# S5 tables on VectorE and a new order of jobs in the S5 stage of a hybrid layer

## The chip, the cores and the metric

The kernel runs on one core of a Trainium2 chip. Five instruction streams run side by side on it and meet only at semaphores: TensorE (PE, matrix products and transposes; PEld is its weight load), VectorE (DVE), ScalarE (ACT), GpSimd (POOL) and SyncE (SP), which here only issues DMAs. The metric is the device time of one execution in microseconds. Before the change it is 669.65 us, the median of three runs (669.63 to 670.72).

## The reference

One layer of a hybrid model over 512 tokens of width 1024, in float32. What matters here is the first of its mixers:

```python
hn = rms_norm(h, norm_mix); proj = hn @ w_in          # u (512), q, k, v (512 each)
# S5: 32 groups of 16 channels, 64 complex states each, A diagonal
bu = einsum('btgc,gnc->btgn', u, B_bar)               # complex
s  = scan over t of  s[t] = A_bar * s[t-1] + bu[t]
y  = einsum('gcn,btgn->btgc', C, s).real + d_skip * u
y  = gelu(y); y_ssm = y * sigmoid(y @ w_glu + b_glu)
y_att = moba_attention(rms(q), rms(k), v)             # 8 heads of 64
h = h + concat(rms(y_ssm), rms(y_att)) @ w_out
h = h + memory_cross_attention(h, mem);  h = h + conv_ffn(h)
```

## The kernel before

All matrix products are float32 made of three reduced products (lines 510 to 512): each operand is split into a high part, written by ScalarE (split_hi, line 483), and a low part, written by VectorE (split_lo, line 496). Weights come in chunks of 1 MB (load_chunk, line 466), issued by SyncE or ScalarE; a chunk holds two units and unit u's place is used again by unit u+4. Units 4 to 7 belong to q, 8 to 11 to k, 12 to 15 to v, 16 to 23 to the memory's keys and values. TensorE takes a unit once its low part is there: 24 products, six for each of the four token tiles (proj, proj_tile, line 1993). A chunk is not loaded before both splits of the chunk that had its place are done.

The S5 stage lies in the first 130 us and shares these engines with the projections. The sequence is cut into 64 chunks of L = 8 steps, the 32 groups into four quarters of 8. For each quarter q:

- Two tables are made from powers of A_bar: w1p (states from inputs, 128x512 twice) and ca (outputs from states, 128x576 twice). `table` (line 860) makes one with five operations, three products and two sums; GpSimd makes all eight tables, in the order w1p 0, ca 0, the power for mem, w1p 1, ca 1, w1p 2, ca 2, w1p 3, ca 3, the power for k.
- TensorE transposes w1p (weights_in, line 2047), and makes the inner kernels from ca (kernels_in, line 2056). ScalarE copies both out of PSUM (lines 1053, 1060), and SyncE spreads the kernels into a block Toeplitz matrix with eight DMAs (t_load, line 655).
- TensorE makes the chunk inputs (states_in, line 2069) from u, which has been written to DRAM and read back in another layout (u_write, u_read, lines 644, 649).
- VectorE runs the recurrence over the 64 chunks (scan, line 1568): it rotates with cos and sin tables (`turns`, line 1490, in four steps; ScalarE then takes two sines), scans, and rotates back into zb.
- TensorE makes the outputs (outputs, line 2083) from the Toeplitz matrix and zb. They go out through ScalarE (y_out), SyncE (y_write, y_back) and VectorE (skip_in, line 1600).

Ahead of that, u = hn @ w_in is made for all 512 channels in four PSUM banks, while x is still being normalised: u_pass, line 2019. The root of x (`root`, line 1402) is one factor per token. TensorE spreads it over partitions (token_factors, line 2008, into bank xb); ScalarE copies that to xbc, and VectorE's u_evac (line 1540) multiplies each of the four banks by it on the way to uT. token_factors stands between the second and the third bank's last products of u. The q and k rows go through head_event (sums of squares, line 1419), a root, and head_rows (the scaling, line 1436), and are then transposed by TensorE (head_transposes, line 2108).

Every engine's order is written out by hand; nothing is rearranged at run time. An instruction that waits stops all that stands behind it on its engine. A bank is filled by TensorE when its last reader has freed it. `link` makes one instruction wait for the one ahead of it on the same engine.

Of the kernel before, what the change touches and what calls it, by code (L numbers as in the profile page):

```python
# [103 lines left out]
def layer(nc, A, out):  # L104
# [9 lines left out]
    with ctx:  # L114
# [98 lines left out]
        piece_in = [sem(f"piece_in{i}") for i in range(len(PIECES))]  # L213
        k_hi, u_hi, u_lo, x0_in = sem("k_hi"), sem("u_hi"), sem("u_lo"), sem("x0_in")
# [402 lines left out]
        def _(sync):  # L617
# [26 lines left out]
            def u_write(q):  # L644
                after_drain(sync, f"u{q}")
                sync.dma_start(scr_u[q * 128:(q + 1) * 128].rearrange("p i k -> p (i k)"), uT[:, q, :])\
                    .then_inc(su_out if q else su0_out, 16)
# [122 lines left out]
        def _(pool):  # L770
# [88 lines left out]

            def table(q, n, v, v_sum, v_dif, o, sign):  # L860
# [3 lines left out]
                t1, t2 = view(ptmp[:, 0, :], QP, n, CG), view(ptmp[:, 1, :], QP, n, CG)  # L864
                by_power = [a[:, g0:g0 + QP, 0:n].unsqueeze(3).to_broadcast(shape) for a in (ps, pw[:, 0], pw[:, 1])]
# [7 lines left out]
            def w1p_table(q):  # L873
                o = [view(w1p[q][:, i, :], QP, L, CG) for i in range(2)]
                table(q, L, bb[:, 0], bc[:, 0], bc[:, 1], o, ALU.add).then_inc(w1p_ready, 1)
                pool.wait_ge(w1p_ready, q + 1)

            def ca_table(q):
                if q >= 2:
                    after_drain(pool, f"yo{q - 2}")  # L880
                o = [view(ca[:, q % 2, i, :], QP, L + 1, CG) for i in range(2)]
                table(q, L + 1, cmat[:, 0], bc[:, 2], cmat[:, 2], o, ALU.subtract).then_inc(ca_ready, 1)
                pool.wait_ge(ca_ready, q + 1)

            nc.gpsimd.tensor_tensor(ps[:, :, :], pw[:, 0], pw[:, 1], ALU.add).then_inc(sums_ok, 1)
            pool.wait_ge(sums_ok, 3)
            w1p_table(0)
            pool.wait_ge(c_in, 16)
            nc.gpsimd.tensor_tensor(bc[:, 2], cmat[:, 0], cmat[:, 1], ALU.add)
            sub(cmat[:, 2], cmat[:, 0], cmat[:, 1]).then_inc(sums_ok, 1)  # L890
            pool.wait_ge(sums_ok, 4)
            ca_table(0)
            pow_event(EVN["mem"])
            pool.wait_ge(sq_done, TT + MT)
            w1p_table(1)
            pool.wait_ge(ph_ready, 1)
            ca_table(1)
            w1p_table(2)
            ca_table(2)
            read(pool, "w1r0")  # L900
            read(pool, "w1i0")
            w1p_table(3)
            ca_table(3)
# [80 lines left out]
        def _(act):  # L984
# [56 lines left out]
            steps_first = lambda a: a.rearrange("p (i k) -> p i k", i=L)  # L1041
            drained(A_(steps_first(xbc), by_step(read(act, "xb")[:, :]), ACT.Copy), "xb")
# [75 lines left out]
            after_drain(act, "u3")  # L1118
            rows("q", qk)
            split_hi(act, 10)  # L1120
            inv_root("q")
# [3 lines left out]
            weights_in(1)  # L1125
            kernels_in(1)
# [7 lines left out]
            y_out(1)  # L1134
            rows("k", qk, (0, 1))
            split_hi(act, 14)
            weights_in(2)
            rows("k", qk, (2, 3))
            kernels_in(2)
# [3 lines left out]
            for i in range(4):  # L1143
                m_hi(i)
# [228 lines left out]
        def _(dve):  # L1373
# [116 lines left out]
            def turns(step):  # L1490
# [4 lines left out]
                if step == 1:  # L1495
                    link(tt(tc, ta, tb, ALU.add))
                    link(V.tensor_scalar_add(tc, tc, MAGIC))
                if step == 2:
# [37 lines left out]
            turns(0)  # L1536
            root("x", xr_ready)
            split_lo(dve, U_Q)

            def u_evac(m):  # L1540

                by_step = lambda a: a.rearrange("p (k i) -> p i k", i=L)
                steps_first = lambda a: a.rearrange("p (i k) -> p i k", i=L)
# [5 lines left out]
            for m in range(4):  # L1549
                u_evac(m)  # L1550
# [971 lines left out]
```

## Time and profile before

| | |
|---|---|
| median of three runs | 669.65 us |
| the profiled execution | 670.81 us, of which the profiled span is 668.8 us |
| TensorE busy, granted clock over the span | 98%, 0.997 of full |
| VectorE, ScalarE, GpSimd busy | 73%, 51%, 26% |
| DMA | 106.99 MB, mean 160 GB/s |

The span begins with the first and ends with the last instruction on the chip. A timeline merges neighbouring instructions of one line and form: "x4" with 2.50 means four instructions that take 2.50 us together; the start of the next row tells their pitch. In brackets stands the idle time ahead of a row and who ended it. A granted clock of 1.00 is 2.4 GHz, 0.50 is 1.2 GHz.

### The profile page before, as it was taken

How to read it: one execution, taken by the hardware profiler on the slowest of the kernel's cores; microseconds unless marked ns; L12 is line 12 of the kernel's file. 1: busy time of each engine (PE TensorE's matmuls, PEld its weight loads, DVE VectorE, ACT ScalarE, POOL GpSimd, SP SyncE). 2: the span in 40 equal slices, each digit the busy share in tenths (PEclk: the TensorE clock that was granted, in tenths of full speed). 3: DMA queues.
4: the chain of work that ended last, by engine and by line, in shares of the span. 5: the costliest groups of instructions: out<-in, count | busy, mean ns of one | idle time of the engine just before them, and what ended most of it. 6: DMA issues, size and time to landing. Idle time of an engine off the chain costs nothing.

```text
span 668.8 us, 10548 instructions
## 1 busy us (share of the span) xinstructions
PE 656.2 (98%) x3914; PEld 542.1 (81%) x3914; DVE 487.2 (73%) x801; ACT 340.6 (51%) x587; POOL 172.5 (26%) x177
## 2 busy tenths in 40 slices
PE   8899999999999999999999999999999999999997
PEld 7688778877888788887998888888888888888886
DVE  5998998578766665557697666666656687868967
ACT  6538564766745464764354333334334345554662
POOL 4998992223220102330000111011110121100000
PEclk9999999999999999999999999999999999999999
DMA  8868515666120404030357555564566446655663
GB/s 296 309 206 130 167 44 145 177 185 221 64 66 1 158 2 188 4 124 0 127 189 249 199 182 188 192 225 151 186 222 218 151 170 223 211 189 140 182 196 125
DMA packets 67737, 106.99 MB, mean 160 GB/s; under 512 B 15792, under 2 KB 40496, under 8 KB 66288
## 3 DMA queue, kind: packets, MB, share of 16 engines
q1 hardware_dynamic: 64528, 100.17, 45.9%
q10 hardware_dynamic: 3168, 6.29, 2.9%
q8 instruction: 24, 0.39, 0.2%
q14 instruction: 17, 0.14, 0.1%
HBM read 89.54 MB, written 15.73 MB: 157 GB/s over the span
## 4 chain that ended last, share of the span: by engine, by line
PE 80%; DVE 11%; ACT 3%; SPq 2%; DMA 2%; issue 1%; POOL 1%; ACTq 0%; DVEq 0%
PE pb L510 23%; PE pb L512 23%; PE pb L511 23%; PE pb L1962 6%; PE pb L1965 4%; DVE F L1384 3%; DVE wring L500 2%; ACT F L993 1%; DMA raw<-in_w_in 1%; SPq L664 1%; DMA F<-scr_y 1%; DVE F L1390 1%; DVE pb L1384 1%; DVE sq L1432 1%; DVE wring L1384 1%
## 5 line engine op out<-in xcount | busy, mean ns | idle before, releaser
L510 PE MATMUL pb<-xs,wring 128*128 128x512 f32 (+1 forms) x400 | 149.6, 374 | 0.7 <-POOL xs L911 0.7
L512 PE MATMUL pb<-xs,wring 128*128 128x512 f32 (+1 forms) x400 | 148.9, 372 | 0.0
L511 PE MATMUL pb<-xs,wring 128*128 128x512 f32 (+1 forms) x400 | 148.9, 372 | 0.0
L1390 DVE SCALAR_TENSOR_TENSOR F<-pb,cols,F 128x511 f32<-128x511 f32 x88 | 65.9, 748 | 71.6 <-ACT F L993 69.7
L500 DVE TENSOR_TENSOR wring<-raw,wring 128x1024 fp32r<-128x1024 f32 x70 | 93.4, 1336 | 8.0 <-ACT wring L489 7.9
L510 PE MATMUL pb<-wring,xs 128*128 128x512 f32 x240 | 98.5, 411 | 0.3 <-DVE wring L503 0.3
L993 ACT ACTIVATE F<-pb,cols 128x512 f32<-128x512 f32 x50 | 38.2, 767 | 115.3 <-PE pb L512 115.2
L512 PE MATMUL pb<-wring,xs 128*128 128x512 f32 x240 | 93.9, 391 | 0.0
L511 PE MATMUL pb<-wring,xs 128*128 128x512 f32 x240 | 93.7, 390 | 0.0
L510 PEld LDWEIGHTS pb<-xs,wring 128*128 128x128 f32 x400 | 75.3, 188 | 14.1 <-issue 1.3
L512 PEld LDWEIGHTS pb<-xs,wring 128*128 128x128 f32 x400 | 75.3, 188 | 13.2
L511 PEld LDWEIGHTS pb<-xs,wring 128*128 128x128 f32 x400 | 75.4, 188 | 13.0
L489 ACT ACTIVATE wring<-raw 128x1024 fp32r<-128x1024 f32 x74 | 77.7, 1054 | 9.3 <-DMA raw<-in_x_wkv 3.2
L510 PE MATMUL pb<-wring,bs 128*128 128x512 f32 x170 | 68.8, 404 | 0.8 <-DVE wring L1384 0.5
L805 POOL TENSOR_TENSOR F<-F 128x256 f32<-128x256 f32 x28 | 23.0, 821 | 172.8 <-DVE F L1384 171.4
L512 PE MATMUL pb<-wring,bs 128*128 128x512 f32 x170 | 66.4, 390 | 0.0
L511 PE MATMUL pb<-wring,bs 128*128 128x512 f32 x170 | 66.3, 390 | 0.0
L1962 PE MATMUL pb<-F 128*64 128x64 f32 (+6 forms) x1056 | 57.6, 256 | 2.4 <-DVE F L1384 0.9
L993 ACT ACTIVATE F<-pb 16x128 f32<-16x128 f32 (+4 forms) x77 | 28.5, 383 | 59.0 <-PE pb L1965 50.2
L1962 PEld LDWEIGHTS pb<-F 128*64 128x64 f32 (+4 forms) x1056 | 45.4, 143 | 14.2 <-issue 12.3
L510 PEld LDWEIGHTS pb<-wring,xs 128*128 128x128 f32 x240 | 45.1, 188 | 11.0 <-DVE wring L503 1.4
L512 PEld LDWEIGHTS pb<-wring,xs 128*128 128x128 f32 x240 | 45.0, 188 | 9.9
(152 smaller groups left out, 1011.1 us busy)
## 6 DMA issues: line engine op xcount, KB each, us to landing
raw<-in_ffn_w_up SPq DMA_DIRECT2D x22, 1024.0 KB, 5.3
F<-in_ffn_w_down SPq DMA_DIRECT2D x11, 1024.0 KB, 4.9
scr_w<-F SPq DMA_DIRECT2D x11, 1024.0 KB, 3.9
F<-in_x SPq DMA_DIRECT2D x8, 512.0 KB, 8.6
raw<-in_w_in ACTq DMA_DIRECT2D x4, 1024.0 KB, 6.3
raw<-in_w_out SPq DMA_DIRECT2D x4, 1024.0 KB, 4.9
raw<-scr_w SPq DMA_DIRECT2D x8, 512.0 KB, 3.8
raw<-scr_w SPq DMA_DIRECT2D x15, 256.0 KB, 4.7
```

The lines of the kernel that those rows point to most:

```text
L489: ins = nc.scalar.activation(w_unit(u, 0), raw_unit(u), ACT.Copy)
L500: ins = nc.vector.tensor_tensor(w_unit(u, 1), raw_unit(u), w_unit(u, 0).bitcast(f32), ALU.subtract)
L510: nc.tensor.matmul(ps, lh, rh, start=first, stop=False)
L511: nc.tensor.matmul(ps, lh, rl_, start=False, stop=False)
L512: return nc.tensor.matmul(ps, ll, rh, start=False, stop=last)
L664: sync.dma_start(toep[d * CG:(d + 1) * CG, :, (L - 1 - d) * CG:], kt[0:CG, :, 0:(d + 1) * CG]).then_inc(t_in[q], 16)
L805: return nc.gpsimd.tensor_tensor(o, a, b, ALU.subtract)
L993: return nc.scalar.activation(o, i, f, **k)
L1384: return V.tensor_tensor(o, a, b, op)
L1390: return V.scalar_tensor_tensor(out=o, in0=a, scalar=s1, in1=b, op0=o1, op1=o2)
L1962: return nc.tensor.matmul(o, l, r, start=start, stop=stop)
L1965: return nc.tensor.transpose(o, i, ident[0:i.shape[0], 0:i.shape[0]])
```

## The change

GpSimd keeps the sums and the two tables of quarter 3. The tables of quarters 0 to 2 go to VectorE, which has a `table` of its own. ScalarE copies the four banks of u to uT as soon as each is filled, and VectorE's u_scale multiplies uT in place once xbc is there; u_ready replaces the bank's release as the signal for u_write. On TensorE the token factors go behind the first q tile, kernels_in(1) behind the tiles of unit 9, the q transposes from unit 10 to unit 11, outputs(1) behind unit 11, and kernels_in(2) behind the third tile of unit 12. On ScalarE the root of q goes behind weights_in(1), y_out(1) behind two k rows and a split, and m_hi ahead of kernels_in(2). On VectorE nearly every job from the root of x to scan(2) has a new place. In `turns` the rounding addition goes from step 1 to step 2.

```diff
         piece_in = [sem(f"piece_in{i}") for i in range(len(PIECES))]
+        u_ready = sem("u_ready")
         k_hi, u_hi, u_lo, x0_in = sem("k_hi"), sem("u_hi"), sem("u_lo"), sem("x0_in")
...
             def u_write(q):
-                after_drain(sync, f"u{q}")
+                sync.wait_ge(u_ready, q + 1)
                 sync.dma_start(scr_u[q * 128:(q + 1) * 128].rearrange("p i k -> p (i k)"), uT[:, q, :])\
...
+            nc.gpsimd.tensor_tensor(ps[:, :, :], pw[:, 0], pw[:, 1], ALU.add).then_inc(sums_ok, 1)
+            pool.wait_ge(c_in, 16)
+            nc.gpsimd.tensor_tensor(bc[:, 2], cmat[:, 0], cmat[:, 1], ALU.add)
+            sub(cmat[:, 2], cmat[:, 0], cmat[:, 1]).then_inc(sums_ok, 1)
+            pow_event(EVN["mem"])
+
             def table(q, n, v, v_sum, v_dif, o, sign):
...
                 t1, t2 = view(ptmp[:, 0, :], QP, n, CG), view(ptmp[:, 1, :], QP, n, CG)
+                o = [view(a, QP, n, CG) for a in o]
                 by_power = [a[:, g0:g0 + QP, 0:n].unsqueeze(3).to_broadcast(shape) for a in (ps, pw[:, 0], pw[:, 1])]
...
-            def w1p_table(q):
-                o = [view(w1p[q][:, i, :], QP, L, CG) for i in range(2)]
-                table(q, L, bb[:, 0], bc[:, 0], bc[:, 1], o, ALU.add).then_inc(w1p_ready, 1)
-                pool.wait_ge(w1p_ready, q + 1)
-
-            def ca_table(q):
-                if q >= 2:
-                    after_drain(pool, f"yo{q - 2}")
-                o = [view(ca[:, q % 2, i, :], QP, L + 1, CG) for i in range(2)]
-                table(q, L + 1, cmat[:, 0], bc[:, 2], cmat[:, 2], o, ALU.subtract).then_inc(ca_ready, 1)
-                pool.wait_ge(ca_ready, q + 1)
-
-            nc.gpsimd.tensor_tensor(ps[:, :, :], pw[:, 0], pw[:, 1], ALU.add).then_inc(sums_ok, 1)
-            pool.wait_ge(sums_ok, 3)
-            w1p_table(0)
-            pool.wait_ge(c_in, 16)
-            nc.gpsimd.tensor_tensor(bc[:, 2], cmat[:, 0], cmat[:, 1], ALU.add)
-            sub(cmat[:, 2], cmat[:, 0], cmat[:, 1]).then_inc(sums_ok, 1)
             pool.wait_ge(sums_ok, 4)
-            ca_table(0)
-            pow_event(EVN["mem"])
-            pool.wait_ge(sq_done, TT + MT)
-            w1p_table(1)
-            pool.wait_ge(ph_ready, 1)
-            ca_table(1)
-            w1p_table(2)
-            ca_table(2)
             read(pool, "w1r0")
             read(pool, "w1i0")
-            w1p_table(3)
-            ca_table(3)
+            pool.wait_ge(w1p_ready, 3)
+            table(3, L, bb[:, 0], bc[:, 0], bc[:, 1], [w1p[3][:, i, :] for i in range(2)], ALU.add).then_inc(w1p_ready, 1)
+            pool.wait_ge(w1p_ready, 4)
+            pool.wait_ge(ca_ready, 3)
+            after_drain(pool, "yo1")
+            table(3, L + 1, cmat[:, 0], bc[:, 2], cmat[:, 2], [ca[:, 1, i, :] for i in range(2)], ALU.subtract)\
+                .then_inc(ca_ready, 1)
             pow_event(EVN["k"])
...
             steps_first = lambda a: a.rearrange("p (i k) -> p i k", i=L)
+            for m in range(4):
+                drained(A_(steps_first(uT[:, m, :]), by_step(read(act, f"u{m}")[:, :]), ACT.Copy), f"u{m}")
             drained(A_(steps_first(xbc), by_step(read(act, "xb")[:, :]), ACT.Copy), "xb")
...
             split_hi(act, 9)
-            after_drain(act, "u3")
+            act.wait_ge(u_ready, 4)
             rows("q", qk)
             split_hi(act, 10)
-            inv_root("q")
             split_hi(act, 11)
...
             weights_in(1)
+            inv_root("q")
             kernels_in(1)
...
                 qt_evac(t)
-            y_out(1)
             rows("k", qk, (0, 1))
             split_hi(act, 14)
+            y_out(1)
             weights_in(2)
             rows("k", qk, (2, 3))
+            for i in range(4):
+                m_hi(i)
             kernels_in(2)
...
             split_hi(act, 16)
-            for i in range(4):
-                m_hi(i)
             split_hi(act, 17)
...
                     link(tt(tc, ta, tb, ALU.add))
+                if step == 2:
                     link(V.tensor_scalar_add(tc, tc, MAGIC))
-                if step == 2:
                     link(stt(tc, tc, MAGIC, ta, ALU.subtract, ALU.subtract))
...
             dve.wait_ge(pw_ready, 1)
-            turns(0)
+            split_lo(dve, U_Q)
+            split_lo(dve, U_Q + 1)
             root("x", xr_ready)
-            split_lo(dve, U_Q)
-
-            def u_evac(m):
-
-                by_step = lambda a: a.rearrange("p (k i) -> p i k", i=L)
-                steps_first = lambda a: a.rearrange("p (i k) -> p i k", i=L)
-                p = read(dve, f"u{m}")
+
+            def table(q, n, v, v_sum, v_dif, o, sign):
+
+                g0 = q * QP
+                shape = [128, QP, n, CG]
+                t1, t2 = (ptmp[:, i, 0:QP * n * CG].rearrange("p (a b c) -> p a b c", a=QP, b=n) for i in range(2))
+                o = [a.rearrange("p (a b c) -> p a b c", a=QP, b=n) for a in o]
+                by_power = [a[:, g0:g0 + QP, 0:n].unsqueeze(3).to_broadcast(shape) for a in (ps, pw[:, 0], pw[:, 1])]
+                re, dif, both = (a[:, g0:g0 + QP, :].unsqueeze(2).to_broadcast(shape) for a in (v, v_dif, v_sum))
+                tt(t1, by_power[0], re, ALU.mult)
+                tt(o[1], by_power[1], dif, ALU.mult)
+                link(tt(t2, by_power[2], both, ALU.mult))
+                tt(o[0], t1, t2, ALU.subtract)
+                return tt(o[1], o[1], t1, sign)
+
+            def w1p_table(q):
+
+                if q == 0:
+                    dve.wait_ge(sums_ok, 3)
+                table(q, L, bb[:, 0], bc[:, 0], bc[:, 1], [w1p[q][:, i, :] for i in range(2)], ALU.add).then_inc(w1p_ready, 1)
+                dve.wait_ge(w1p_ready, q + 1)
+
+            def ca_table(q):
+
+                if q == 0:
+                    dve.wait_ge(sums_ok, 4)
+                if q == 2:
+                    after_drain(dve, "yo0")
+                    dve.wait_ge(w1p_ready, 4)
+                table(q, L + 1, cmat[:, 0], bc[:, 2], cmat[:, 2], [ca[:, q % 2, i, :] for i in range(2)], ALU.subtract)\
+                    .then_inc(ca_ready, 1)
+                dve.wait_ge(ca_ready, q + 1)
+
+            def u_scale(m):
+
+                after_drain(dve, f"u{m}")
                 if m == 0:
                     after_drain(dve, "xb")
-                drained(tt(steps_first(uT[:, m, :]), by_step(p[:, :]), steps_first(xbc), ALU.mult), f"u{m}")
-
-            for m in range(4):
-                u_evac(m)
+                tt(uT[:, m, :], uT[:, m, :], xbc, ALU.mult).then_inc(u_ready, 1)
+
+            turns(0)
             turns(1)
-            split_lo(dve, U_Q + 1)
+            u_scale(0)
+            w1p_table(0)
+            for m in range(1, 4):
+                u_scale(m)
             split_lo(dve, U_Q + 2)
             turns(2)
+            ca_table(0)
             split_lo(dve, U_Q + 3)
...
             split_lo(dve, 9)
+            w1p_table(1)
+            ca_table(1)
             head_event("q", qk, range(TT), H, "q")
             split_lo(dve, 10)
+            split_lo(dve, 11)
+            w1p_table(2)
             head_rows("q", qk, range(TT), H, HD)
-            split_lo(dve, 11)
             scan(1)
             split_lo(dve, 12)
+            ca_table(2)
+            split_lo(dve, 13)
+            head_event("k", qk, (0, 1), H, "k", False)
+            split_lo(dve, 14)
             dve.wait_ge(gain_in, 16)
...
             root("mem", mem_ready)
-            split_lo(dve, 13)
+            head_event("k", qk, (2, 3), H, "k")
             skip_in(0)
-            head_event("k", qk, (0, 1), H, "k", False)
-            split_lo(dve, 14)
-            head_event("k", qk, (2, 3), H, "k")
             scan(2)
...
             split_lo(dve, 15)
+            head_rows("k", qk, range(TT), H, HD)
             split_lo(dve, 16)
-            head_rows("k", qk, range(TT), H, HD)
             skip_in(1)
...
                             filled(last, f"u{m}")
-                            if m == 1:
-                                pe.wait_ge(xr_ready, 1)
-                                token_factors("xb", "x")
                 if k0 + n in (2, 4, 6):
...
-            proj(4, U_Q, "q")
+            for t in range(TT):
+                proj_tile(4, U_Q, "q", t)
+                if t == 0:
+                    pe.wait_ge(xr_ready, 1)
+                    token_factors("xb", "x")
             def weights_in(q):
...
             weights_in(1)
-            kernels_in(1)
             for t in range(TT):
...
                     states_in(1)
+            kernels_in(1)
+            proj(10, U_K, "k")
             for t in range(TT):
                 head_transposes("qt", 0, qk, t)
-                proj_tile(10, U_K, "k", t)
+                proj_tile(11, U_K, "k", t)
             outputs(1)
-            proj(11, U_K, "k")
             weights_in(2)
-            kernels_in(2)
             for t in range(TT):
...
                     states_in(2)
+                if t == 2:
+                    kernels_in(2)
             for t in range(TT):
```

## Rows read from the trace of the kernel before

**Rows 1.** The page's first part: busy time, share of span, instructions.

```profile
PE 656.2 (98%) x3914; PEld 542.1 (81%) x3914; DVE 487.2 (73%) x801; ACT 340.6 (51%) x587; POOL 172.5 (26%) x177
```

**Rows 2.** TensorE's waits, whole span: total us, times, longest us.

```profile
PE pb L1965 <- DVE rs L1384: 2.6, 1, 2.6
...
PE pb L1962 <- DVE F L1384: 0.9, 1, 0.9
...
PE pb L1962 <- ACT F L993: 0.4, 1, 0.4
```

**Rows 3.** Stretches of TensorE: us, busy (instructions), granted clock, DMA share, GB/s.

```profile
28.00:30.00 2.00, 0.88 (x4) 1.00 0.82 326
...
32.00:34.00 2.00, 2.00 (x7) 0.50 0.00 0
```

**Rows 4.** TensorE's timeline: start us, us, engine, line, operation, out<-in, count.

```profile
31.47 1.11 PE L1965 MATMUL pb<-ident,rs 128*128 128x128 f32 x4 [2.59 <-DVE rs L1384]
32.24 2.57 PE L2023 MATMUL pb<-xs,wring 128*128 128x512 f32 x6
34.65 0.39 PE L510 MATMUL pb<-wring,xs 128*128 128x512 f32 x1
...
40.09 0.49 PE L510 MATMUL pb<-wring,xs 128*128 128x512 f32 x1
...
48.04 1.15 PE L1962 MATMUL pb<-F 128*64 128x64 f32 x32
...
52.07 0.66 PE L1962 MATMUL pb<-F 64*16 64x128 f32 x32
...
65.12 2.24 PE L1962 MATMUL pb<-F 128*64 128x64 f32 x96
...
84.91 2.24 PE L1962 MATMUL pb<-F 128*64 128x64 f32 x96 [0.92 <-DVE F L1384]
...
109.37 2.24 PE L1962 MATMUL pb<-F 128*64 128x64 f32 x96
```

**Rows 5.** VectorE's timeline, 37 to 114 us, columns as in rows 4.

```profile
37.22 1.12 DVE L1497 TENSOR_SCALAR F<-F 128x1024 f32<-128x1024 f32 x1
...
53.96 0.43 DVE L1384 TENSOR_TENSOR pb<-pb,F 128x256 f32<-128x256 f32 x1 [0.96 <-ACT F L993]
...
59.93 1.67 DVE L500 TENSOR_TENSOR wring<-raw,wring 128x1024 fp32r<-128x1024 f32 x1
61.52 2.83 DVE L1432 TENSOR_REDUCE sq<-pbuf 128x8 f32<-128x512 f32 x4
...
67.79 1.10 DVE L1384 TENSOR_TENSOR rt<-rt,ms 128x32 f32<-128x32 f32 x1
...
70.96 5.67 DVE L1384 TENSOR_TENSOR F<-F,rs 128x512 f32<-128x512 f32 x4
...
84.62 1.27 DVE L500 TENSOR_TENSOR wring<-raw,wring 128x1024 fp32r<-128x1024 f32 x1
...
98.48 0.43 DVE L1384 TENSOR_TENSOR pb<-pb,F 128x256 f32<-128x256 f32 x1
...
107.75 2.35 DVE L500 TENSOR_TENSOR wring<-raw,wring 128x1024 fp32r<-128x1024 f32 x2
110.02 0.18 DVE L1384 TENSOR_TENSOR rt<-rs 128x32 f32<-128x32 f32 x1
...
110.91 2.50 DVE L1384 TENSOR_TENSOR F<-F,rs 128x512 f32<-128x512 f32 x4
113.32 0.74 DVE L1390 SCALAR_TENSOR_TENSOR F<-F,cols 128x512 f32<-128x512 f32 x1
```

**Rows 6.** GpSimd's timeline, columns as in rows 4.

```profile
36.17 1.61 POOL L889 TENSOR_TENSOR bc<-F 128x256 f32<-128x256 f32 x1
...
67.78 1.06 POOL L779 TENSOR_TENSOR F<-ps,F 128x512 f32<-128x512 f32 x1
```

**Rows 7.** Timelines of ScalarE and SyncE's queue, and line L664's landing times.

```profile
32.62 0.60 ACT L993 ACTIVATE F<-pb 128x512 f32<-128x512 f32 x1 [5.79 <-PE pb L1965]
...
51.83 1.06 ACT L993 ACTIVATE F<-F 128x1024 f32<-128x1024 f32 x1 [3.47 <-DVE F L1390]
...
56.12 5.27 SPq L664 DMA_DIRECT2D F<-F  x8
...
DMA to landing us min/median/max: 1.8/2.4/4.4
```

## The prediction

> **What bounds the kernel now.** I read the page's busy table first, then TensorE's waits, then the granted clock around its longest wait, then the timelines of TensorE, VectorE, GpSimd, ScalarE and SyncE from 26 to 125 us. TensorE is busy 98% of the span [rows 1]: a change in the S5 stage can gain only what TensorE idles or loses there. In that stage it has three waits that the change touches: 2.59 us for the root of x (the transposes of xb), 0.92 us ahead of outputs(1), and 0.35 us ahead of kernels_in(1) [rows 2, 4]. The first costs more than its idle time. The granted clock is 1.00 before it and 0.50, the 1.2 GHz level, behind it [rows 3]. The six u products behind it take from 32.24 to the next product at 34.65, 2.41 us, while the 24 products from 34.65 to 40.09 take 0.227 each, which is 1.36 for six [rows 4]. With the four transposes ahead of them the lost clock is about 1.2 us.
>
> VectorE is nearly always busy from 26 to 105 us too, but much of it is waiting inside instructions. Four multiplies of 128x512 take 5.67 us at 71 us, beside GpSimd's tables, and 2.50 (starts 110.91 to 113.32, 0.60 each) when GpSimd is still; a 128x32 step of a root takes 1.10 beside GpSimd and 0.22 alone (110.02 to 110.91 for four) [rows 5]. GpSimd at that time runs table operations of 1.06 us end to end [rows 6]. Instructions that read PSUM and reductions are not stretched: a scan takes 53.96 to 59.93, 5.97 us, with GpSimd busy, and four reductions 2.83 [rows 5].
>
> **Prices on a quiet VectorE** [rows 5]. 128x512: 0.60 (above). 128x1024: the two splits from 107.75 to 110.02, 1.14 each. 128x576 by interpolation: 0.67. A step that the next one waits for: the 0.22 of a root's 128x32 step would be about 0.1 at the rate of the larger ones, so 0.12 extra. A table has five operations and two such waits: 3.24 for w1p (512), 3.59 for ca (576). The trace has no table on VectorE; 0.60 an operation is the lower bound (same shape, also a broadcast operand), the 1.42 of the 71 us row is the upper one (3.2 to 7.1 a table). I take the lower, since GpSimd is then still for five of the six tables. Six tables: 20.5 us added to VectorE.
>
> The rounding step of the turns (L1497, 1.12 us) starts at 37.22 while a GpSimd operation runs 36.17 to 37.78 [rows 5, 6]; what is left behind that is 0.56, and I price it, and the clamp of turns(3), at 0.58. In the Trainium skill, "VectorE: DVE Perf Modes", section "Mode 2×_2P", an fp32 operation with one tensor operand in SBUF goes two elements a cycle, which is 0.53 us here; priced at the row's full 1.12 instead, both together would put the sines 1.1 us later. The trace agrees with the page once GpSimd's part is taken off.
>
> **The change part by part, on the clock of the trace of before.**
>
> *Start.* The token factors go behind the first q tile. At 28.89 TensorE goes on with six u products (1.36) and the tile (1.36) until 31.6. VectorE is free for splits 4 and 5 at 26.55 (where turns(0) started) and done at 28.8; then the root: 0.9 quiet, 2.5 as it was beside GpSimd (it ended the wait at 31.47). GpSimd has only three short sums there now. I take 1.7: ready at 30.5, at worst 31.3, before 31.6. The whole wait and the slow clock go: TensorE is 2.59 + 1.2 = 3.8 us ahead. The four u copies on ScalarE (0.60 each, as the xb copy) lie in the 5.8 us that it idles ahead of 32.62 [rows 7]; without that cover they would cost 0.6 each on the q tiles. u_scale costs VectorE what u_evac did.
>
> *VectorE to the first scan.* Root 30.5; turns(0) 2.39 and turns(1) 1.26: 34.15; u_scale(0) 34.75; w1p table 0 38.0; u_scale 1 to 3 39.8; split 6 40.95; turns(2) 0.70 + 2 x 1.26: 44.15; ca table 0 47.75; split 7 48.9; turns(3) 0.70 + 1.14: 50.75. Before it was 51.83, where the sines start [rows 7]: 1.1 earlier. kernels_in(0) on TensorE is due at 52.07 - 3.8 = 48.3 [rows 4], so its table is just in time (a slip of 0.6 us is a wait). u_write(0) goes at 34.8 and not 34.04, and SyncE's later queue with it; its data came back near 42.2 for states_in(0) at 48.04 [rows 4], and now come near 43.2 for 44.2: one microsecond of slack.
>
> *outputs(0).* It needs Toeplitz loads that start behind ScalarE's kernel copies, and those behind the sines. The eight issues began at 56.12 and take 5.27; the last begins 0.6 before their end and lands a median 2.4 later, 63.2 [rows 7]; now 62.1. TensorE arrives at 65.12 - 3.8 = 61.3 [rows 4] and waits 0.8. Of the 3.8 us lead 3.0 are left.
>
> *To scan(1).* Scan(0) 53.0 to 59.0. Then split 9 (1.14), tables w1p 1 and ca 1 (6.83), the q reductions (2.95), splits 10 and 11 (2.27), table w1p 2 (3.24): 75.45. Now GpSimd, released by that table, starts its own quarter, five operations of 1.06 to 1.3 us, just as head_rows("q") starts: 3.3 us quiet (110.02 to 113.32). Beside GpSimd's tables its last three steps of the root and its rows took 67.79 to 76.63, 8.8 where 3.1 would do [rows 5]. Here only one such table runs, about 5.7 us, so I charge 5.0 more: 83.75. TensorE wants the first q row at about 78 and gets it at 80.6: a wait of some 2.5 us that did not exist. Scan(1) needs 5.7 to drain its banks: 89.5. outputs(1) starts 0.5 behind that, as before (84.38, then 84.91 [rows 4]): 90.0, with proj(11), 5.45 us, now ahead of it. 90.0 - 5.45 = 84.55 against 84.91: the lead is down to 0.4.
>
> *To scan(2), which decides.* Split 12 and table ca 2: 94.45. That releases GpSimd's ca table. Beside it VectorE does splits 13 and 14, two pairs of reductions, the root of mem, hbglu, skip_in(0): 6.85 quiet. Before, the same list with split 12 took 84.62 to 98.48 [rows 5]: 13.9 against 8.0 quiet, 5.9 lost to some eight GpSimd operations. Now there are five, two of which run under the reductions: between 2.5 and 6 lost, I take 4.5. Scan(2) starts at 105.8 (98.48 before), has drained at 111.5, and outputs(2) starts at 112.05 against 109.37 [rows 4]. TensorE arrives at 90.0 + (109.37 - 84.91 - 5.45) = 109.05. So it waits 3.0 us and is 2.7 behind; a wait of 2.59 brought the slow clock once, so I add its 1.2 again: 3.9. The other release of outputs(2) comes sooner: kernels_in(2) leaves TensorE near 98.8, ScalarE copies it behind m_hi (3.3 us) until 102.3, eight issues and the landing [rows 7] make 110.0.
>
> *Behind it* VectorE is loose again. Split 15 comes at 116.1, so ScalarE's load of chunk 9 goes 7 us later than before, and split 18, the last kernel copies and Toeplitz loads follow: about 133.3 for an outputs(3) due at 130.06 + 3.9 = 134. No new wait, with 0.7 to spare.
>
> **Sum.** The lead of 3.8 us is cut by 0.8 at outputs(0) and by 2.6 at outputs(1), and VectorE's list takes it below nothing at outputs(2): 112.05 - 109.37 = 2.7, and 1.2 for the clock, +3.9 us. The profiled execution took 670.81 with a span of 668.8; it would be 674.7. It lies 1.16 above the median of the runs, 669.65, so the median becomes 673.6.
>
> **Rivals.**
> 1. *VectorE keeps up: faster.* If GpSimd's last quarter holds VectorE little, because its operations fall under the reductions and wait steps, up to 9.5 us of my list go, and TensorE sets the pace: 3.8 - 0.8 + 0.92 + 0.35 = 4.3 us gained, 665.4; with half of it gone, scan(2) drains at 106.7, outputs(2) at 107.2: 667.5. It decides from scan(2) drained before 108.5, three microseconds less than my sum. For it: GpSimd keeps one of its four quarters beside VectorE. Against: the tables are 20.5 us of new work in a list that had under 3 us idle, and the 8.8 us at head_rows("q"). 0.24, at 666.5, between the two.
> 2. *Both cancel.* Scan(2) 1.5 to 2.5 us earlier than summed, outputs(2) at its Toeplitz loads (110.0), no slow clock: 669.4 to 670.6. 0.14.
> 3. *GpSimd's quarter costs VectorE its whole length.* The root's step at 67.79 waited out one whole operation (1.10 against 1.06 [rows 5, 6]). If every VectorE step with two SBUF inputs does, the five w1p operations cost 5.7 in place of 5.0 and the five ca operations 6.2 in place of 4.5, and outputs(2) comes 2.4 later: +6.3, 676.0. Against: from 84.62 to 98.48 eight operations took only 5.9 us from VectorE. 0.14, and in it the late load of chunk 9 and u's slack of 1.0 us, which would add to the same side. The Trainium skill, "SBUF — State Buffer", section "Who interferes with whom", has the port that the two engines share as a lock for a whole instruction; the 1.10 us step agrees with it, the 5.9 us only in part.
> 4. *The forecast:* +2.5 to +5.5. 0.48, at 673.6; its own range is 671.5 to 675.2.
>
> **How the numbers follow.** A measurement of this kernel can tell 0.2%, 1.3 us. Slower by more: cases 3 and 4, 0.62. Faster: case 1, 0.24. Within: 0.14. The range reaches from 666.3, past the middle of case 1, to 676.5; a tenth is left out on either side.
>
> **What would show it.** In the changed profile: no wait and clock 1.00 at 30 us; VectorE's table operations at 0.60 and 0.67; sines near 50.8; a wait at outputs(0) near 1 us; a wait of 2 to 3 us at the first q transposes near 80; scan(2) starting near 105.8 and a wait ahead of outputs(2) with a granted clock of 0.5 behind it. Wrong if scan(2) starts before 102.5, or if TensorE has no wait over 1 us between 60 and 115.

## The result, and the profile after

| | before | after |
|---|---|---|
| median | 669.96 us (4 runs, 669.63 to 670.72) | 674.59 us (4 runs, 674.46 to 674.96) |
| the profiled execution, its span | 670.81, 668.8 us | 674.46, 672.7 us |

The ratio is 1.0068 (95% interval 1.0051 to 1.0086): slower, 4.6 us by the medians and 3.7 by the profiled executions. The forecast was 673.6, in a range of 666.3 to 676.5.

The page's busy line of the changed kernel, and TensorE's waits in it (total us, times, longest), which answer to [rows 1] and [rows 2]:

```profile
PE 654.6 (97%) x3914; PEld 540.6 (80%) x3914; DVE 496.0 (74%) x831; ACT 343.1 (51%) x591; POOL 124.2 (18%) x147
...
PE pb L1988 <- DVE F L1373: 3.8, 2, 2.4
PE pb L1988 <- DMA F<-scr_u: 2.6, 1, 2.6
...
PE pb L1991 <- ACT F L980: 1.4, 1, 1.4
```

The root's wait, 2.6 us before, is no longer among the long ones. Three others stand there instead: 2.6 for u's data, 3.8 for VectorE (2.4 at outputs(2), 1.5 at outputs(1)), 1.4 for ScalarE. TensorE's timeline says where (start, duration, engine, line, operation, count, and in brackets the idle time ahead and its releaser); it answers to [rows 4]:

```profile
31.45 0.65 PE L1991 MATMUL pb<-ident,rs 128*128 128x128 f32 x4 [0.86 <-DVE rs L1373]
...
46.47 1.97 PE L1988 MATMUL pb<-F 128*64 128x64 f32 x32 [2.57 <-DMA F<-scr_u]
...
52.00 0.66 PE L1988 MATMUL pb<-F 64*16 64x128 f32 x32
...
65.07 2.24 PE L1988 MATMUL pb<-F 128*64 128x64 f32 x96
...
81.52 0.66 PE L1991 MATMUL pb<-ident,F 128*128 128x128 f32 x4 [0.16 <-DVE F L1373]
...
90.53 2.24 PE L1988 MATMUL pb<-F 128*64 128x64 f32 x96 [1.47 <-DVE F L1373]
...
111.93 2.24 PE L1988 MATMUL pb<-F 128*64 128x64 f32 x96 [2.38 <-DVE F L1373]
...
124.03 0.63 PE L1991 MATMUL pb<-ident,F 128*128 128x128 f32 x4 [1.39 <-ACT F L980]
...
134.18 2.66 PE L1988 MATMUL pb<-F 64*128 64x128 f32 x100
```

In this order: transposes of xb, states_in(0), kernels_in(0), outputs(0), the first q transposes, outputs(1), outputs(2), the first k transposes, outputs(3). The root's wait is 0.86 there. Beside [rows 4], states_in(0) could have begun at 46.47 - 2.57 = 43.90 where it began at 48.04: TensorE was 4.1 us ahead. Of this, 1.2 come from the products of u, which the change doesn't touch: they were done at 29.07, where the kernel before had six of them (1.36 us) still to do at 28.89. Already from 6.26 it took 4.18 us for nine of them, where the changed kernel from 6.87 took 3.52 for thirteen; why is not shown. At kernels_in(0) it is 0.07 ahead (52.00 against 52.07), at outputs(0) 0.05. At outputs(1) it is 0.2 behind (90.53 against 84.91 and the 5.45 of proj(11), now ahead of it), at outputs(2) 2.6 (111.93 against 109.37), at outputs(3) 4.1 (134.18 against 130.06, the row below). The span is 3.9 longer. So the whole lead goes between 44 and 52 us, and the loss is made between 90 and 134.

```profile
130.06 2.66 PE L1962 MATMUL pb<-F 64*128 64x128 f32 x100
```

The granted clock, in windows of TensorE as in [rows 3] (us, busy, granted clock, DMA share, GB/s):

```profile
32.00:34.00 2.00, 2.00 (x11) 1.00 0.00 0
46.00:48.00 2.00, 1.53 (x28) 0.61 1.01 341
48.00:50.00 2.00, 2.00 (x14) 0.54 0.96 284
...
112.00:114.00 2.00, 2.00 (x96) 1.00 0.13 29
```

At 32 us it now is 1.00, where it was 0.50. But it falls at 46 to 50, behind the wait for u. From states_in(0) to kernels_in(0) the same work took 4.03 us before and takes 5.53: the clock takes 1.5 us of the lead and the wait the other 2.6. Behind the 2.38 us wait at outputs(2) it stays at 1.00.

VectorE's timeline (as [rows 5]), and behind it GpSimd's two tables (as [rows 6]; the first operation of each):

```profile
35.57 0.68 DVE L1373 TENSOR_TENSOR F<-ps,F 128x512 f32<-128x512 f32 x1
...
41.77 0.69 DVE L1487 TENSOR_SCALAR F<-F 128x1024 f32<-128x1024 f32 x1
...
64.22 0.76 DVE L1373 TENSOR_TENSOR F<-ps,F 128x576 f32<-128x576 f32 x1
...
76.54 1.02 DVE L1373 TENSOR_TENSOR rt<-rt,ms 128x32 f32<-128x32 f32 x1
...
79.64 4.72 DVE L1373 TENSOR_TENSOR F<-F,rs 128x512 f32<-128x512 f32 x4
84.28 0.42 DVE L1373 TENSOR_TENSOR pb<-pb,F 128x256 f32<-128x256 f32 x1
...
97.53 1.89 DVE L501 TENSOR_TENSOR wring<-raw,wring 128x1024 fp32r<-128x1024 f32 x1
99.34 1.14 DVE L1651 TENSOR_SCALAR hbglu<-cols 128x4 f32<-128x4 f32 x1
...
100.58 1.40 DVE L1373 TENSOR_TENSOR rt<-rt,ms 128x2 f32<-128x2 f32 x1
...
105.68 0.43 DVE L1373 TENSOR_TENSOR pb<-pb,F 128x256 f32<-128x256 f32 x1
```

```profile
76.44 1.06 POOL L780 TENSOR_TENSOR F<-ps,F 128x512 f32<-128x512 f32 x1 [22.97 <-DVE F L1373]
...
95.41 1.79 POOL L780 TENSOR_TENSOR F<-ps,F 128x576 f32<-128x576 f32 x1 [12.80 <-DVE F L1373]
```

The tables run at 0.60 and 0.67 an operation, 64.22 being the first of ca 1. Beside GpSimd the root's steps take 1.0 each (76.54) and the q rows 4.72 (79.64), where [rows 5] have 0.22 a step and 2.50. Scan(1) starts at 84.28. From 97.53 split 14, hbglu and the root of mem stand beside GpSimd's second table: hbglu (99.34, four columns) takes 1.14 and a step of the root (100.58, two columns) 1.40. Scan(2) starts at 105.68.

ScalarE's queue and sines, and SyncE's queue for u (as [rows 7]); then the same places of the kernel before (u_write(0), u_read(0), the load of chunk 4):

```profile
34.90 0.43 ACTq L473 DMA_DIRECT2D raw<-in_w_in  x1
...
51.72 1.07 ACT L980 ACTIVATE F<-F 128x1024 f32<-128x1024 f32 x1 [7.58 <-DVE F L1379]
...
116.11 0.37 ACTq L473 DMA_DIRECT2D raw<-in_x_wkv  x1
...
35.68 0.33 SPq L647 DMA_DIRECT2D scr_u<-F  x1
40.92 3.97 SPq L654 DMA_DIRECT2D F<-scr_u  x8
```

```profile
34.04 0.33 SPq L646 DMA_DIRECT2D scr_u<-F  x1
36.61 3.64 SPq L653 DMA_DIRECT2D F<-scr_u  x8
...
40.10 0.45 ACTq L472 DMA_DIRECT2D raw<-in_w_in  x1
```

ScalarE's load of chunk 4, 1 MB, is issued at 34.90, ahead of u_write(0) at 35.68; before, it was issued at 40.10, six microseconds behind u_write(0) at 34.04. It waits for both splits of the chunk that had its place, units 4 and 5, and VectorE now makes their low parts ahead of the root. The read that needs the written data begins 2.57 us behind the write before (36.61), and 5.24 behind it now (40.92).

### The profile page after: what moved, and what is told of

It reads as the page before. It is cut to its first block, busy times and chain, and to the rows that moved or that the text cites. A ratio compares the mean times of both kernels' runs of the same rounds, so it can differ in the third digit from the quotient of the medians.

```text
span 672.7 us, 10553 instructions
## 1 busy us (share of the span) xinstructions
PE 654.6 (97%) x3914; PEld 540.6 (80%) x3914; DVE 496.0 (74%) x831; ACT 343.1 (51%) x591; POOL 124.2 (18%) x147
## 4 chain that ended last, share of the span: by engine, by line
PE 74%; DVE 14%; DMA 4%; ACT 2%; issue 2%; SPq 2%; POOL 1%; DVEq 0%; ACTq 0%
PE pb L511 22%; PE pb L513 22%; PE pb L512 22%; DVE F L1373 5%; PE pb L1988 5%; PE pb L1991 4%; DMA raw<-in_w_in 3%; DVE wring L501 2%; ACT F L980 1%; DVE sq L1421 1%; DVE pb L1373 1%; SPq L665 1%; DMA raw<-in_x_wkv 1%; DMA F<-scr_y 1%; DVE F L1379 1%
## 5 line engine op out<-in xcount | busy, mean ns | idle before, releaser
L501 DVE TENSOR_TENSOR wring<-raw,wring 128x1024 fp32r<-128x1024 f32 x70 | 89.4, 1280 | 5.5 <-ACT wring L490 5.3
L1373 DVE TENSOR_TENSOR F<-F 128x512 f32<-128x512 f32 (+2 forms) x86 | 59.0, 704 | 1.1
L980 ACT ACTIVATE F<-pb 16x128 f32<-16x128 f32 (+4 forms) x81 | 30.6, 393 | 55.5 <-PE pb L1991 40.0
L511 PEld LDWEIGHTS pb<-wring,xs 128*128 128x128 f32 x240 | 45.3, 189 | 10.8 <-DVE wring L504 1.4
```

The source lines that it names most:

```text
L501: ins = nc.vector.tensor_tensor(w_unit(u, 1), raw_unit(u), w_unit(u, 0).bitcast(f32), ALU.subtract)
L511: nc.tensor.matmul(ps, lh, rh, start=first, stop=False)
L980: return nc.scalar.activation(o, i, f, **k)
L1373: return V.tensor_tensor(o, a, b, op)
```

## Experiments

**The theories.** Theory 1 is the forecast's account with the trace's corrections: VectorE's list sets outputs(1) and outputs(2), GpSimd's quarter takes a fixed toll from it wherever it falls, the early lead is lost again whatever takes it, and the late split 15 (so late chunk 9, so late kernel copies) makes the wait of 1.39 us. The rivals on record: the load of chunk 4 is the loss (A), the wait of 1.39 only stands in place of another (B), scan(2) alone sets the time (C), something behind the S5 stage does (D). That the toll depends on which of VectorE's jobs stands beside GpSimd came up only with the third run, as theory 2.

### Chunk 4 behind u's write

```diff
+            act.wait_ge(su0_out, 16)      # u_write(0) has landed
             load_chunk(act, 4)
```

> Theory 1 (two later places set the time: VectorE's list up to scan(2), then the late chunk 9): the wait of 2.57 us at states_in(0) goes, u's write lands in 2.5 us again and not 5.2, TensorE is 2.5 us earlier up to outputs(0), loses that at outputs(0) (about 1) and at the first q transposes or outputs(1) (the rest), and outputs(2) still starts near 111.9: 674.6, within 0.5 of the changed kernel. Rival A (the lead lost at states_in(0) behind the 1 MB load is the loss): 2.5 us faster, 672.0.

Measured 673.67 us (5 runs, 673.00 to 674.71), ratio to before 1.0058 (1.0044 to 1.0071). The wait for u falls to 1.36 us and the clock stays at full speed, so kernels_in(0) begins at 48.85. The lead is then spent at places that had no wait: 1.35 at proj(8) for the banks of q, 1.21 at the first q transposes. The waits at outputs(1) and outputs(2) are as long as they were, 1.47 and 2.35. So the load explains where the lead went and hardly the time, 0.9 us of it: the run lies 0.4 below theory 1's band and 1.7 above rival A. The 0.9 is not clear of the spread of the runs (its slowest, 674.71, lies among those of the changed kernel); the profile has outputs(3) at 133.39, 0.8 earlier.

### Split 15 ahead of m_lo

```diff
             scan(2)
+            split_lo(dve, 15)
             for i in range(4):
                 m_lo(i)                   # each of its parts now signals m_done
-            split_lo(dve, 15)
...
+            act.wait_ge(m_done, KD)
             rows("v", vrow, (0,))
```

> Theory 1: split 15 ends 3.2 us earlier, chunk 9 is loaded that much earlier, ScalarE's split 18 and the last kernel copies follow, and the wait of 1.39 us at the first k transposes goes; outputs(2) stays at 111.9. 673.2. Rival B (that wait only stands in place of the wait for the Toeplitz loads of outputs(3)): no change, 674.6.

Measured 672.93 (672.89 to 673.34), ratio 1.0045 (1.0031 to 1.0058). The wait at the first k transposes is gone and outputs(3) comes at 132.36 and not 134.18:

```profile
122.23 0.61 PE L1992 MATMUL pb<-ident,F 128*128 128x128 f32 x4
```

The 1.39 us is shown to hang on split 15, and is worth 1.7; rival B is out. In the same profile the clock stays at 1.00 behind a wait of 2.45 us for u, and TensorE, ahead again, then waits 2.37 us at outputs(0) for the Toeplitz loads, with the clock at 0.50 behind it. Yet outputs(2) comes at 111.70: this lead too is lost again.

### Scan(2) ahead of the small jobs

```diff
             split_lo(dve, 14)
+            scan(2)
             dve.wait_ge(gain_in, 16)
...
             skip_in(0)
-            scan(2)
```

Between the two stand hbglu, the root of mem, two k reductions and skip_in(0).

> scan(2) goes ahead of four of VectorE's jobs (hbglu, the root of mem, the second pair of k reductions, skip_in(0)), so it starts near 99.4 and not 105.7, and the wait of 2.4 us ahead of outputs(2) goes (outputs(2) near 109.7). Theory 1 (two places in series): split 15 and with it chunk 9 and the last kernel copies stay where they were, so the first k transposes still start near 124.0 behind a wait of 3.6 us: 674.6, within 0.5. Rival C (scan(2) alone sets the time): 2.2 faster, 672.4.

Measured 670.79 (11 runs, 669.88 to 671.79), ratio 1.0014 (1.0005 to 1.0023). Theory 1 had expected no gain: it falls in its fixed toll, and the time is lower even than the rival's. VectorE's hbglu and the reduction behind the mem root, the first operation of GpSimd's second table, and outputs(2) on TensorE:

```profile
104.76 0.16 DVE L1652 TENSOR_SCALAR hbglu<-cols 128x4 f32<-128x4 f32 x1
...
105.50 1.40 DVE L1421 TENSOR_REDUCE sq<-F 128x8 f32<-128x512 f32 x2
...
94.88 1.80 POOL L780 TENSOR_TENSOR F<-ps,F 128x576 f32<-128x576 f32 x1 [12.80 <-DVE F L1373]
...
109.06 2.24 PE L1988 MATMUL pb<-F 128*64 128x64 f32 x96
```

GpSimd's table begins about where it did and runs until 102.8; the scan (98.81 to 104.76) now stands beside its later part and takes what it always takes. The small jobs come when GpSimd is still: from hbglu to the reduction 0.74 us (104.76 to 105.50), where the changed kernel needs 4.15 (99.34 to 103.49). outputs(2) has no wait. Theory 2 takes over: what VectorE loses beside GpSimd depends on the job that stands there; a scan or a reduction loses nothing, a chain of small steps loses nearly all its time. The Trainium skill, "SBUF — State Buffer", section "Who interferes with whom", puts it as a rule: VectorE's instructions with two SBUF inputs contend with GpSimd's reads, those with at most one outside the two-port modes and reductions don't. The trace agrees: a scan's operations have at most one SBUF input, and it takes 5.95 beside GpSimd's table here and 5.97 in [rows 5], as long as with GpSimd still (84.28 to 90.23 in the changed kernel, 5.95).

### The last two together

> Both edits of the two kernels before. Theory 1: outputs(2) near 109.7, k transposes some 3.3 us earlier: 671.2, more than the two alone together (0 and -1.4). Rival C: 672.4, as scan(2) alone. Rival D (something behind the S5 stage, y_back or skip_in(2), sets the time): 674.

Measured 670.61 (11 runs, 669.69 to 673.70), ratio 1.0011 (0.9997 to 1.0024): no more than scan(2) alone. With scan(2) early split 15 is done near 112 even where it was not moved (the run before), and chunk 9 no longer holds the k transposes: they start at 119.86 in both runs.

### All tables back on GpSimd

The new order everywhere, but GpSimd's `table` and its order of before, and none on VectorE.

> All eight tables are back on GpSimd, everything else of the change stays. Theory 2 (the 20.5 us of tables on VectorE, and what GpSimd's quarter takes from the jobs it then meets, are the loss; the new order by itself is a gain): outputs(1) near 88.9, outputs(2) near 108.4, no wait at the k transposes: 669.7, 4.9 faster than the changed kernel. Rival (the new order is the loss, by the load of chunk 4 ahead of u and m_hi ahead of the kernel copies): 674.

Measured 672.01 (12 runs, 670.49 to 673.47), ratio 1.0029 (1.0020 to 1.0038): between the two expectations. Neither half is the whole: the new order alone is 2.1 us slower than the kernel before, and the tables on VectorE cost 2.6 more. The four q rows take 6.53 us in it, beside GpSimd's tables. Where the 2.1 us are lost is not shown: in its profile outputs(3) comes at 129.87, 0.2 ahead of the kernel before, and the span is the same 668.8.

### Quarter 3 on VectorE too

```diff
             skip_in(0)
             scan(2)
+            w1p_table(3)
+            ca_table(3)
```

GpSimd's two tables are taken out.

> Quarter 3's tables also on VectorE, behind scan(2); GpSimd has none. No contention is left, for 6.8 us more of tables. Theory 2: the q rows take 3.3 us, scan(2) starts near 99.3, outputs(2) at 108.4; but split 15 still comes near 116.4, so chunk 9 and the last kernel copies are as late as in the changed kernel and the k transposes wait some 4.6 us until 124: 674.3. Rival (chunk 9 gates nothing): 671.1 as with the hold.

Measured 671.95 (12 runs, 670.55 to 673.54), ratio 1.0027 (1.0018 to 1.0035). Theory 2 missed by 2.4 us: it had priced two more tables as pushing all behind them. The q rows are quiet, outputs(2) comes at 108.33. The tables do push split 15 and so chunk 9: the k transposes wait 2.04 us, and the clock halves behind them:

```profile
122.28 0.73 PE L1987 MATMUL pb<-ident,F 128*128 128x128 f32 x4 [2.04 <-ACT F L970]
...
124.00:126.00 2.00, 2.00 (x7) 0.50 1.05 407
```

outputs(3) comes at 134.01, as in the changed kernel. Yet the span is 2.3 us shorter: three later waits (0.56 for ScalarE, 0.34 for VectorE, 0.68 for GpSimd, between 146 and 162 us in the changed kernel), 1.6 together, don't occur. Why they don't, and where the rest comes from, was not tried.

### GpSimd waits for the q rows

```diff
             pool.wait_ge(w1p_ready, 3)
+            pool.wait_ge(xn_ready, TT)      # head_rows of q done
             table(3, L, ...)
```

GpSimd's first table starts 3.5 us later, beside scan(1), and nothing else moves.

> GpSimd's table w1p 3 is held until head_rows of q is done, so that it runs beside scan(1), which reads PSUM. Theory 2 (what VectorE loses beside GpSimd depends on what stands beside it; 4.4 us at the q rows): the root and the four q rows take 3.3 us and not 8.0, scan(1) starts near 79.8 and not 84.3, no wait at outputs(1), scan(2) starts near 101.3 and not 105.7, outputs(2) at 108.4: 3.5 faster, 671.1. Rival (the table beside scan(1) holds that as much as the rows): scan(1) takes longer by 4 us and the time stays at 674.6.

Measured 669.05 (12 runs, 668.05 to 672.40), ratio 0.9990 (0.9979 to 1.0001): 5.5 us less than the changed kernel, more than its whole loss of 4.6, from one line. VectorE's root steps, q rows and the start of scan(1), GpSimd's first operation, and outputs(2):

```profile
76.55 0.19 DVE L1374 TENSOR_TENSOR rt<-rt,ms 128x32 f32<-128x32 f32 x1
...
77.22 2.50 DVE L1374 TENSOR_TENSOR F<-F,rs 128x512 f32<-128x512 f32 x4
79.64 0.42 DVE L1374 TENSOR_TENSOR pb<-pb,F 128x256 f32<-128x256 f32 x1
...
79.89 1.06 POOL L780 TENSOR_TENSOR F<-ps,F 128x512 f32<-128x512 f32 x1 [26.40 <-DVE F L1374]
...
107.82 2.24 PE L1989 MATMUL pb<-F 128*64 128x64 f32 x96
```

From 76.33 to 79.64 the root and the rows take 3.3 us and not 8.0, and the scan from 79.64 to 85.59 is as long as ever. outputs(1) comes at 88.69, outputs(2) at 107.82, outputs(3) at 128.86, no wait of TensorE but u's is above 0.2 us between 46 and 135. More came than the 3.5 that were expected: 4.1 at outputs(2), and 1.2 more behind it, where the wait at the k transposes falls from 1.39 to 0.18.

### The three edits together

Chunk 4 behind u's write, scan(2) early, GpSimd held.

> The hold of the kernel before, scan(2) ahead of four jobs, and chunk 4 loaded behind u's write. Theory 2: TensorE keeps most of its early lead: outputs(0) near 63, no waits at the q rows and outputs(1) (86.7), outputs(2) near 106 at its Toeplitz loads, outputs(3) near 127.6: 6.5 faster than the changed kernel, 668.0, and 2 faster than the kernel before. Rival (beside the S5 stage, something later takes it back, y_back or the logits): not below 669.5.

Measured 667.30 (5 runs, 666.68 to 667.78), ratio 0.9957 (0.9944 to 0.9970): faster than both kernels. TensorE at states_in(0), kernels_in(0) and proj(8), u_read(0), and the clock at 46 us:

```profile
45.34 1.15 PE L1990 MATMUL pb<-F 128*64 128x64 f32 x32 [1.42 <-DMA F<-scr_u]
...
49.36 0.66 PE L1990 MATMUL pb<-F 64*16 64x128 f32 x32
...
58.31 0.47 PE L511 MATMUL pb<-wring,xs 128*128 128x512 f32 x1 [1.26 <-ACT pbuf L981]
...
37.69 3.89 SPq L654 DMA_DIRECT2D F<-scr_u  x8
...
46.00:48.00 2.00, 2.00 (x25) 1.00 1.01 298
```

The read begins 2.03 us behind its write (35.66), the wait for it is 1.42, and the clock stays at 1.00: from states_in(0) to kernels_in(0) it is 4.02 us again. outputs(2) comes at 106.55 and outputs(3) at 127.23, 2.8 ahead of the kernel before.

### The same without chunk 4's wait

> The three-edit version without the wait of ScalarE ahead of its load of chunk 4, so with only GpSimd's first table held back and scan(2) moved up. It says what that load costs where VectorE is no longer late behind it. Theory: the wait for u's read is 2.5 us again with half the granted clock behind it (1.2 us more), 2.3 us over the three-edit version at that place; 1.26 of it are given back at proj(8), which then doesn't wait: 668.4 (668.0 to 668.8). Rival A: all of it is given back, 667.3. Rival B: nothing is, 669.6.

Measured 668.71 (11 runs, 665.98 to 671.07), ratio 0.9976 (0.9963 to 0.9990). Where VectorE is no longer late behind it, the load of chunk 4 is worth 1.4 us by the medians, and not 0.9. The median fits theory 1's arithmetic (2.3 at its place, less what proj(8) gives back) better than either rival's (667.3, 669.6), but the runs spread over 5 us and the two intervals overlap; the profile has outputs(2) at 108.28, 1.7 behind the three-edit version. Beside GpSimd held back alone (669.05) the early scan(2) adds 0.3, which is within the spread: with VectorE relieved it has little left to gain.

### u_scale(0) ahead of turns(1)

```diff
             turns(0)
+            u_scale(0)
             turns(1)
-            u_scale(0)
```

> u's write is set by VectorE's u_scale(0), which stands behind turns(1). It goes ahead of turns(1), 1.2 us earlier; the table behind both is ready when it was. The wait of 1.42 us that the chunk inputs of quarter 0 still had for u's read should fall to about 0.2. Theory: the next bound is the 1.26 us wait of proj(8) for the banks of q, which ScalarE's row copies set behind the sines and those behind VectorE's list; it does not move, so that wait grows by what the other loses and the time stays at 667.3 (667.0 to 667.6). Rival: the copies follow TensorE's own q products and the gain is kept to the end: 666.1.

Measured 667.21 (8 runs, 666.17 to 669.32), ratio 0.9962 (0.9949 to 0.9974): no different from 667.30. TensorE at states_in(0) and at proj(8):

```profile
44.29 1.15 PE L1990 MATMUL pb<-F 128*64 128x64 f32 x32
...
58.68 0.47 PE L511 MATMUL pb<-wring,xs 128*128 128x512 f32 x1 [2.05 <-ACT pbuf L981]
```

states_in(0) has no wait left; kernels_in(0) now waits 0.56 for VectorE's table, and proj(8) waits 2.05 and not 1.26. The bound there is now the end of the q rows on ScalarE, which stands behind the sines (51.70 in the three-edit version, 51.72 in the changed kernel) and so behind VectorE's list.

### The start alone

The kernel before with the token factors moved, ScalarE's copies of u, u_scale, and splits 4 and 5 ahead of the root; all tables on GpSimd, all later orders old.

> The kernel before with the early part of the change alone: token factors behind the first q tile, the four copies of u on ScalarE, u_scale in place, splits 4 and 5 ahead of the root of x. All tables stay on GpSimd, all later orders as before. Theory: TensorE is some 3 us ahead at 40 us, and the lead is lost before 125 us, since the chunk inputs need u's round trip (with ScalarE's load of chunk 4 ahead of it) and outputs(1) and outputs(2) come off VectorE's list, which is unchanged: 669.5 to 670.2, no difference. Rival: the lead is kept to the end, 666.5.

Measured 672.88 (5 runs, 672.21 to 673.05), ratio 1.0041 (1.0028 to 1.0054): both expectations missed. The slow clock at 32 us is gone, and still it loses. TensorE's product that waits, two of VectorE's rows, and the sines:

```profile
46.23 0.50 PE L511 MATMUL pb<-wring,xs 128*128 128x512 f32 x1 [3.16 <-DVE wring L501]
...
34.73 7.77 DVE L1387 TENSOR_TENSOR F<-F 128x512 f32<-128x512 f32 x5
...
54.06 1.06 ACT L994 ACTIVATE F<-F 128x1024 f32<-128x1024 f32 x1 [9.36 <-DVE F L1393]
```

The four u_scale multiplies and one step of turns read SBUF on both sides and stand beside GpSimd's tables: 7.77 us, where the changed kernel does them beside a still GpSimd. In the kernel before, u_evac took one side from PSUM, and its four multiplies took 2.48 beside GpSimd. TensorE waits 3.16 us for split 6 (its clock stays at 1.00), the sines are late by 2.2 (54.06 against 51.83), and outputs(0) follows at 66.31. By these rows the early part needs the tables off GpSimd in that stretch; no run tried that alone.

## Why the prediction was right in size and where its steps missed

- **The root's wait and the clock at 32 us: right but for 0.86.** The root came at 31.31, the late end given, and left a wait of 0.86, so 2.9 of the 3.8 us that were summed are the change's. That 4.1 are there at 43.90 is luck: the other 1.2 come from the products of u.
- **Prices of a table.** 0.60 and 0.67 an operation as priced, the lower bound of the two. The rounding step took 0.69 on a quiet VectorE and not the 0.58 that was read out of a row beside GpSimd; with the root 0.8 late the sines came at 51.72, not 50.8, as early as before.
- **u's round trip: missed.** "One microsecond of slack" assumed the write's landing of before. The step that failed is the count of what the moved jobs release: splits 4 and 5, made early, let ScalarE issue its load of chunk 4 at 34.90, ahead of u_write, where it had come behind it. 2.57 us of wait and 1.5 of clock took the whole lead where the forecast had 0.8 lost at outputs(0). That wait did not come, as TensorE was late for it (with split 15 moved, where TensorE was not, it came with 2.37). The miss cost the forecast little, since VectorE's list sets outputs(1) and outputs(2) whatever TensorE's lead is: with chunk 4 behind u's write both waits stayed.
- **The first q transposes: wait missed, cause right.** Root and rows took 7.97 us (76.31 to 84.28), 4.7 more than quiet; 5.0 were charged. TensorE, without its lead, waited 0.16 and not 2.5. outputs(1) at 90.53 (forecast 90.0).
- **The list to scan(2): right.** 4.1 us lost beside GpSimd (0.7 in split 14, 1.0 in hbglu, 2.4 in the root of mem, by the rows against the same steps quiet), 4.5 charged; the list began 0.5 us late, was 0.6 shorter, and scan(2) came at 105.68 against 105.8, outputs(2) at 111.93 against 112.05.
- **The clock behind outputs(2): missed.** 1.2 us were added for it; it stayed at 1.00 behind a wait of 2.38 us.
- **"No new wait, with 0.7 to spare": missed.** Chunk 9, issued at 116.11 and not 109.06, put split 18 and the kernel copies late: 1.39 us at the k transposes. It is about the size of the clock's term, so outputs(3) still came at 134.18 for a forecast of 134. The sum to the profiled execution, 674.7 against 674.46, was right by luck, through two errors that cancel.
- **From the profiled execution to the median.** The 1.16 us by which the profile of before lies over its median were taken off again; the profile of after lies 0.13 under its own. This is where the missing 1.0 us between 673.6 and 674.59 is.
- **The rivals.** Rival 1's point of decision was right: with scan(2) earlier, outputs(2) has no wait, and the time falls; it needed GpSimd's tables beside scans, which this change doesn't arrange. Rival 3 (each step waits out a whole operation) is too hard: the five w1p operations took 4.7 us from VectorE where it had 5.7, the ca ones 4.1 where it had 6.2, and two reductions beside these lost nothing (1.40).

Shown by undoing one thing each: split 15 (1.7), scan(2) behind the small jobs (3.8), GpSimd's first table beside the q rows (5.5). The load of chunk 4 (0.9 in the changed kernel, 1.4 with VectorE relieved) is shown as the cause of the wait for u; its share of the time is within the spread of the runs. They overlap: together, without the split, 7.3. What stays open is why waits of 2.57 us (here), 2.37 (split 15 moved) and 2.04 (quarter 3 on VectorE) halved the clock and ones of 2.38 (here), 2.45 (split 15 moved) and 3.16 (the start alone) did not, where the new order loses its 2.1 us with all tables on GpSimd, and the three late waits of the run with quarter 3 on VectorE.

## What to carry to other kernels

When two engines disturb each other, choose what stands beside what before choosing who does the work: the same GpSimd table cost 4.7 us beside a root and its rows and nothing beside a scan out of PSUM, and one wait on GpSimd turned a loss of 4.6 us into none. For every job that is moved forward, list the DMAs that it releases with their new times, since a megabyte issued 0.8 us ahead of a small write doubled that write's round trip. A lead at one place is worth only what the next bound leaves of it: follow it to the last stage before counting it.

## What the runs showed of the hardware

- ScalarE issued its load of chunk 4 at 34.90, though split_hi(7), which stands ahead of it in the list, began only at 35.90 and took 1.05: here the issue of a DMA waited neither for the end nor for the start of the activation ahead of it.
- The write of a quarter of u and the issue of its read took 2.0 us (three edits) to 2.6 (before) and 5.2 with 1 MB issued 0.8 us ahead.
- The loss is on both sides, but unequal: the last sum of GpSimd's first table took 1.73 in the changed kernel and 1.30 beside the scan, while VectorE's hbglu, beside the second table, went from 0.16 to 1.14.
